# First modulation in column tiles, and smaller pieces of statistics, casts and loads in the attention

### Which function is being tuned?

```python
mod_ctx = (silu(c_ctx) @ w_ada + b_ada)[None, None, :]     # w_ada (1024, 6144)
mod_lat = (silu(c) @ w_ada + b_ada)[:, None, :]
shift1, scale1, gate1, shift2, scale2, gate2 = split(mod, 6)
h = rmsnorm(x, w_norm1) * (1.0 + scale1) + shift1
proj = h @ w_in                                            # q, k, v, u, g
o = diff_attention(q, keys, vals, lam)                     # softmax(s1) - lam * softmax(s2)
glu = u[..., :512] * sigmoid(u[..., 512:])
cv = silu(layernorm(dwconv(glu, w_conv_dw)))               # layernorm over the 512 channels
merged = sigmoid(g1) * (rmsnorm(o) @ w_attn_proj) + sigmoid(g2) * (cv @ w_conv_proj)
x = x + gate1 * (merged @ w_out)
```

### Which lines change?

The first modulation takes the condition as the stationary operand, padded to 32 columns, and moves 128 weight columns at a time into one of four column tiles; the rows that result are copied out and transposed back into columns. The statistics of the convolution take ones as the stationary operand and move the sums in the same four tiles; VectorE picks the diagonal of the 32 equal rows with a mask and reduces it. The cast of w_out goes in 64 pieces beside those of the MLP weights instead of in one. The modulation weights of the attention are loaded in eighths instead of quarters, ahead of the other waiting loads, the first of them in the loop and no longer ahead of it; VectorE's accumulations start 52 steps ahead of their use, three steps apart, instead of 70 and four.

```diff
--- before.py
+++ after.py
@@ -149,6 +149,8 @@
     b.ls = sb("ls", [128, 4], F32)
     b.wa = [sb(f"wa{i}", [128, 8, 512], F32) for i in range(3)]
     b.wa.append(over("wa3", [128, 8, 512], F32))
+    b.scP = sb("scP", [128, 8, 32], F32)
+    b.rowM = [sb(f"rowM{i}", [128, 128], F32) for i in range(4)]
     return b
 
 
@@ -199,6 +201,7 @@
     G.wait_ge(k.setup_pool, 1)
     G.affine_select(out=c.identf[:], in_=c.identf[:], compare_op=ALU.not_equal, fill=1.0,
                     base=0, pattern=[[-1, 128]], channel_multiplier=1).then_inc(k.setup_pool, 1)
+    G.memset(b.scP[:], 0.0)
     G.memset(b.rowsA[:], 0.0).then_inc(k.setup_pool, 1)
     G.memset(c.nhalf[:], -0.5).then_inc(k.setup_pool, 1)
     G.memset(b.rowsW[:], 0.0).then_inc(k.setup_pool, 1)
@@ -258,11 +261,15 @@
     T.wait_ge(k.setup_pool, 3)
     T.transpose(out=p.pa[:, 0:NROWS_A], in_=b.rowsA[0:NROWS_A, :], identity=c.identf[0:NROWS_A, 0:NROWS_A]).then_inc(k.cols_pe, 1)
     T.wait_ge(k.silu_c, 1)
-    pmod = p.pmod[:, 0:32].rearrange("p (j s) -> p j s", s=2)
-    for i in range(4):
+    for i, bank in enumerate((p.pq, p.pk, p.pv, p.pmod)):
         T.wait_ge(k.ld_wa[i], 16)
-        for jj in range(4):
-            last = mm_group(T, pmod[:, i * 4 + jj, :], [(b.wa[i][:, kk, jj * 128:(jj + 1) * 128], c.scT[:, kk, :]) for kk in range(8)])
+        for kk in range(8):
+            for jj in range(4):
+                last = T.matmul(bank[32 * jj:32 * jj + 32, 0:128], lhsT=b.scP[:, kk, :], rhs=b.wa[i][:, kk, jj * 128:(jj + 1) * 128],
+                                start=(kk == 0), stop=(kk == 7), tile_position=(0, 32 * jj), skip_group_check=True)
+        last.then_inc(k.cols_pe, 1)
+        T.wait_ge(k.cols_dve, 3 + i)
+        last = T.transpose(out=p.pa[:, i * 128:(i + 1) * 128], in_=b.rowM[i][:, :], identity=c.identf[:, :])
     last.then_inc(k.mod_mm, 1)
 
 
@@ -280,9 +287,12 @@
     V.tensor_copy(out=c.identb[:], in_=c.identf[:]).then_inc(k.cols_dve, 1)
     V.wait_ge(k.cols_pe, 1)
     V.tensor_copy(out=c.colsA[:], in_=p.pa[:, 0:NROWS_A]).then_inc(k.cols_dve, 1)
+    for i, bank in enumerate((p.pq, p.pk, p.pv, p.pmod)):
+        V.wait_ge(k.cols_pe, 2 + i)
+        V.tensor_copy(out=b.rowM[i][:], in_=bank[:, 0:128]).then_inc(k.cols_dve, 1)
     V.wait_ge(k.mod_mm, 1)
     V.wait_ge(k.cols_dve, 2)
-    pmod = p.pmod[:, 0:32].rearrange("p (j s) -> p j s", s=2)
+    pmod = p.pa[:].rearrange("p (j e) -> p j e", e=32)
     for s in range(2):
         last = V.tensor_tensor(out=c.modT[:, 0:16, s], in0=pmod[:, :, s], in1=c.colsA[:, C_BADA:C_BADA + 16], op=ALU.add)
     last.then_inc(k.mod_sum, 1)
@@ -294,7 +304,7 @@
 
 def p0_vector_late(nc, k):
     V, c, b, p = nc.vector, k.c, k.p0, k.p1
-    V.wait_ge(k.cols_pe, 2)
+    V.wait_ge(k.cols_pe, 6)
     V.tensor_copy(out=c.colsC[:], in_=p.pmod[:, 0:132])
     V.tensor_copy(out=c.colsW[:], in_=p.pmod[:, 256:384]).then_inc(k.cols_dve, 1)
     V.wait_ge(k.ld_lam, 80)
@@ -308,8 +318,9 @@
 def p0_scalar(nc, k):
     S, c, b = nc.scalar, k.c, k.p0
     S.wait_ge(k.cols_dve, 2)
-    S.activation(out=c.scT[:].rearrange("p k s -> p s k"), in_=c.colsA[:, C_CS:C_CS + 16].rearrange("p (s k) -> p s k", s=2),
-                 func=AF.Silu).then_inc(k.silu_c, 1)
+    cs = c.colsA[:, C_CS:C_CS + 16].rearrange("p (s k) -> p s k", s=2)
+    S.activation(out=b.scP[:].rearrange("p k e -> p e k")[:, 0:2, :], in_=cs, func=AF.Silu).then_inc(k.silu_c, 1)
+    S.activation(out=c.scT[:].rearrange("p k s -> p s k"), in_=cs, func=AF.Silu)
 
 
 def lam_scalar(nc, k):
@@ -929,6 +940,7 @@
         G.dma_start(out=k.wup_scr.rearrange("j p k n -> (j p) (k n)")[r * 44:(r + 1) * 44, :],
                     in_=k.w_up.rearrange("j p k n -> (j p) (k n)")[r * 44:(r + 1) * 44, :]).then_inc(k.st_wc, 16)
         G.dma_start(out=k.wdn_scr[r * 44:(r + 1) * 44, :], in_=k.w_down[r * 44:(r + 1) * 44, :]).then_inc(k.st_wc, 16)
+        G.dma_start(out=k.wout_scr[r * 16:(r + 1) * 16, :], in_=k.w_out[r * 16:(r + 1) * 16, :]).then_inc(k.st_wc, 16)
 
     ends = {n + ns - 1: u for u, (_, _, _, ns, _, n) in enumerate(units)}
     conv_end = {side[m][3][-1]: x for x, m in enumerate(convs)}
@@ -954,9 +966,8 @@
             G.wait_ge(k.side_mm, mods[-1] + 1)
             G.dma_start(out=b.wap[:], in_=k.w_attn_proj.rearrange("(k p) n -> p k n", p=128)).then_inc(k.ld_wm, 16)
             G.dma_start(out=b.wcp[:], in_=k.w_conv_proj.rearrange("(k p) n -> p k n", p=128)).then_inc(k.ld_wm, 16)
-            G.dma_start(out=k.wout_scr[:, :], in_=k.w_out[:, :]).then_inc(k.st_wc, 16)
     assert side[stats[-1]][3][-1] + 14 < NSTEP + 16
-    G.wait_ge(k.st_wc, 16 * 129)
+    G.wait_ge(k.st_wc, 16 * 192)
     phase_end(G, k, 2)
 
 
@@ -1009,9 +1020,9 @@
         if x >= 1 and part == 0:
             Y.wait_ge(k.macc_done, 16 * x)
         c0 = 2048 + 512 * x
-        Y.dma_start(out=b.wr[:, 2 * part:2 * part + 2, :],
-                    in_=k.w_ada.rearrange("(k p) n -> p k n", p=128)[:, 2 * part:2 * part + 2, c0:c0 + 512]).then_inc(k.ld_wr, 16)
-        if x in (0, 1, 6, 7) and part == 3:
+        Y.dma_start(out=b.wr[:, part:part + 1, :],
+                    in_=k.w_ada.rearrange("(k p) n -> p k n", p=128)[:, part:part + 1, c0:c0 + 512]).then_inc(k.ld_wr, 16)
+        if x in (0, 1, 6, 7) and part == 7:
             if x >= 1:
                 m = mods[1 if x == 6 else x - 1]
                 Y.wait_ge(k.side_free[m % 2], m // 2 + 1)
@@ -1035,10 +1046,8 @@
         load_h(0, part)
     load_prompt(0)
     load_conv(1)
-    for part in range(4):
-        load_mod(0, part)
     load_prompt(1)
-    later = [("h", 1, part) for part in range(4)] + [("head", 1, part) for part in range(4)]
+    later = [("mod", 0, part) for part in range(8)] + [("h", 1, part) for part in range(4)] + [("head", 1, part) for part in range(4)]
     nx, ng, nm, no = 2, 2, 1, 0
     for n in range(NSTEP + 16):
         if later and n % 2 == 0:
@@ -1063,7 +1072,7 @@
                 Y.wait_ge(k.side_free[m % 2], m // 2 + 1)
                 Y.dma_start(out=k.onT_scr[h, :, q0:q0 + QB], in_=b.onTg[x % 2][:]).then_inc(k.st_on[x % 2], 16)
             elif w[0] in ("row", "col") and nm < 8:
-                later += [("mod", nm, part) for part in range(4)]
+                later[:0] = [("mod", nm, part) for part in range(8)]
                 nm += 1
         for d in range(9, 17, 2):
             if n - d in stat_end:
@@ -1183,8 +1192,9 @@
         elif kind == "stat":
             T.wait_ge(k.cs_done, 10 * (g + 1))
             for i, src in ((0, b.csum), (1, b.csq)):
-                for q in range(4):
-                    last = T.matmul(px[:, 4 * i + q:4 * i + q + 1], lhsT=src[:, q:512:4], rhs=c.onesf[:, 0:1], start=True, stop=True)
+                for jj in range(4):
+                    last = T.matmul(px[32 * jj:32 * jj + 32, 128 * i:128 * i + 128], lhsT=c.onesf[:, 0:32], rhs=src[:, 128 * jj:128 * jj + 128],
+                                    start=True, stop=True, tile_position=(0, 32 * jj), skip_group_check=True)
         elif kind == "row":
             s = p
             if p == 0:
@@ -1325,7 +1335,13 @@
         elif kind == "stat":
             if g >= 1:
                 V.wait_ge(k.ln_step, 6 * g - 4)
-            V.tensor_copy(out=b.cst[:], in_=px[:, 0:8]).then_inc(k.side_free[m % 2], 1)
+                V.wait_ge(k.cn_done, 8 * g)
+            picked = b.lnb[:, 0, 0:256].rearrange("p (a i j) -> p a i j", a=2, j=4)
+            V.tensor_tensor(out=picked, in0=px[:, 0:256].rearrange("p (a i j) -> p a i j", a=2, j=4),
+                            in1=b.mask[:].unsqueeze(1).unsqueeze(3).broadcast_to([128, 2, 32, 4]), op=ALU.mult).then_inc(k.stat_pick, 1)
+            V.wait_ge(k.stat_pick, g + 1)
+            V.tensor_reduce(out=b.cst[:].rearrange("p (a j) -> p a j", a=2), in_=picked.rearrange("p a i j -> p a j i"),
+                            axis=AX.X, op=ALU.add).then_inc(k.side_free[m % 2], 1)
         elif kind == "outT":
             x = outs.index(m)
             if x >= 2:
@@ -1340,7 +1356,7 @@
 
         kk, s = i // 2, i % 2
         if i == 0:
-            V.wait_ge(k.ld_wr, 64 * (x + 1))
+            V.wait_ge(k.ld_wr, 128 * (x + 1))
             if x >= 2:
                 V.wait_ge(k.side_mm, mods[x - 2] + 1)
         a = b.acc[x % 2][:, s, :]
@@ -1355,9 +1371,9 @@
     halves = {n0 + (j + 1) * (ns // 2) - 1: (u, j) for u, (_, _, _, ns, _, n0) in enumerate(units) for j in range(2)}
     mod_at = {}
     for x in range(8):
-        n0 = side[mods[x]][3][0] - 70
+        n0 = side[mods[x]][3][0] - 52
         for i in range(16):
-            mod_at[n0 + 4 * i] = (x, i)
+            mod_at[n0 + 3 * i] = (x, i)
 
     V.wait_ge(k.setup_pool, 7)
     V.tensor_reduce(out=b.mask[:], in_=c.identf[:].rearrange("p (b m) -> p m b", m=32), axis=AX.X, op=ALU.add).then_inc(k.wc_done, 1)
@@ -2057,7 +2073,7 @@
     k.wc_done, k.onb_done, k.row_half, k.row_mm = sem("wc_done"), sem("onb_done"), sem("row_half"), sem("row_mm")
```

(2 more changed lines are left out.)

### What did one profiled run look like?

How to read it: one execution, slowest core, us unless ns; L and a number is a source line. 1 busy time by engine, 2 the same in 40 slices (tenths; PEclk the granted TensorE clock), 3 DMA queues, 4 the chain that set the end, 5 groups by cost and what they waited for, 6 DMA issues and landing times.

```text
span 3531.7 us, 106143 instructions; the slowest of 8 cores (3495.3 to 3531.7 us)
## 1 busy us (share of the span) xinstructions
PE 3313.4 (94%) x41048; PEld 1987.5 (56%) x41048; DVE 1800.1 (51%) x3150; ACT 2143.6 (61%) x3124; POOL 1113.1 (32%) x1253
## 2 busy tenths in 40 slices
PE   7999989998989999899999699989999999999998
PEld 6455556666656666666777544434444444555443
DVE  0555325444434454334334255565676567666655
ACT  1666657776766777677777655454555555455553
POOL 1111002313222331323212266743333333333333
PEclk9999999999999999999999899999999999999999
DMA  9987772434333443623211289972111110111111
GB/s 197 172 160 167 173 171 61 106 92 115 68 87 92 95 105 100 114 66 79 75 51 45 62 289 301 305 235 66 45 40 66 66 54 29 65 50 51 57 54 42
DMA packets 265558, 376.76 MB, mean 107 GB/s; under 512 B 49087, under 2 KB 195355, under 8 KB 263980
## 3 DMA queue, kind: packets, MB, share of 16 engines
q1 hardware_dynamic: 242556, 320.65, 31.6%
q0 software_dynamic: 22512, 49.34, 8.2%
HBM read 287.20 MB, written 134.08 MB: 119 GB/s over the span
## 4 chain that ended last, share of the span: by engine, by line
PE 64%; ACT 12%; issue 9%; POOL 8%; DVE 4%; DMA 2%; SPq 1%; POOLq 0%; ACTq 0%; DVEq 0%
PE pO L1146 10%; PE pD L1867 10%; PE pS L1127 9%; PE pX L1164 9%; POOL actT L1825 6%; ACT PT L1247 6%; PE pM L55 4%; PE pa L55 3%; PE pb L55 3%; ACT ta L1939 2%; ACT ta L1951 2%; PE pX L1175 2%; PE pq L55 2%; PE pk L55 2%; PE pA L55 2%
## 5 line engine op out<-in xcount | busy, mean ns | idle before, releaser
L1247 ACT ACTIVATE PT<-pS 128x1024 bf16<-128x1024 f32 x1152 | 1107.2, 1025 | 408.9 <-PE pS L1127 408.1
L1146 PE MATMUL pO<-Vh,PT 64*128 64x129 bf16 x16384 | 663.2, 220 | 28.8 <-issue 24.3
L1146 PEld LDWEIGHTS pO<-Vh,PT 64*128 64x128 bf16 x16384 | 528.7, 96 | 36.4 <-issue 29.6
L1127 PE MATMUL pS<-qTt,kTh 64*128 64x128 bf16 x8192 | 415.6, 220 | 56.3 <-ACT PT L1247 37.3
L1825 POOL TENSOR_TENSOR actT<-ta,tb 128x510 bf16<-128x510 f32 (+3 forms) x242 | 286.6, 1184 | 459.5 <-ACT ta L1939 383.4
L1867 PE MATMUL pD<-wdn,actT 128*128 128x512 bf16 (+3 forms) x1804 | 399.0, 379 | 4.1 <-POOL actT L1825 3.7
L1127 PEld LDWEIGHTS pS<-qTt,kTh 64*128 64x128 bf16 x8192 | 263.2, 95 | 229.4 <-issue 224.8
L1951 ACT ACTIVATE ta<-pa,colsC 128x510 f32<-128x510 f32 (+3 forms) x242 | 157.0, 649 | 380.8 <-POOL actT L1825 308.0
L2013 DVE SCALAR_TENSOR_TENSOR ta<-pa,colsC,ta 128x510 f32<-128x510 f32 (+3 forms) x484 | 339.1, 701 | 94.0 <-ACT ta L1951 54.3
L2013 DVE SCALAR_TENSOR_TENSOR tb<-pb,colsC,tb 128x510 f32<-128x510 f32 (+3 forms) x484 | 337.7, 698 | 27.3 <-DVE tb L2013 1.4
L1164 PE MATMUL pX<-hTw,wg 128*128 128x512 bf16 x1280 | 341.1, 390 | 3.4 <-issue 2.2
(11 more groups left out here) (199 smaller groups left out, 4689.8 us busy)
## 6 DMA issues: line engine op xcount, KB each, us to landing
xt<-xs SPq DMA_DIRECT2D x40, 512.0 KB, 10.4
g_scr<-gt SPq DMA_DIRECT2D x160, 128.0 KB, 1.8
gr<-g_scr SPq DMA_DIRECT2D x80, 256.0 KB, 7.8
x3t<-xs SPq DMA_DIRECT2D x40, 512.0 KB, 6.8
x_scr<-x1t SPq DMA_DIRECT2D x40, 512.0 KB, 4.3
xh<-x_scr SPq DMA_DIRECT2D x34, 512.0 KB
xc<-gluT_scr SPq DMA_DIRECT2D x128, 135.0 KB, 3.1
wr<-w_ada SPq DMA_DIRECT2D x32, 512.0 KB, 6.8
```

The source lines that it names most:

```text
L1127: last = T.matmul(b.pS[n % 2][:, a, t * 128:(t + 1) * 128], lhsT=keys(u, nt * ss + t)[a * 64:(a + 1) * 64, :], rhs=b.qTt[u % 4][a * 64:(a ...
L1146: last = T.matmul(b.pO[:, r, a * VW:a * VW + 129], lhsT=b.PT[n % 4][64 * r:64 * r + 64, a * 512 + t * 128:a * 512 + (t + 1) * 128], rhs=va ...
L1247: S.activation(out=b.PT[n % 4][:], in_=b.pS[n % 2][:].rearrange("p a q -> p (a q)"), func=AF.Exp, scale=0.125).then_inc(k.exp_done, 1)
```

### How long did it take before?

| | before |
|---|---|
| median of three runs | 3531.48 us |
| lowest, highest | 3528.26, 3638.04 us |
| profiled execution, its own time | 3533.25 us |
| span of the slowest core (cores: 3495.3 to 3531.7) | 3531.7 us |
| busy TensorE | 3313.4 us (94%) |
| busy ScalarE | 2143.6 us (61%) |
| busy VectorE | 1800.1 us (51%) |
| busy GpSimd | 1113.1 us (32%) |
| granted TensorE clock, slowest core | 0.980 |
| GpSimd's DMA queue, share of 16 engines | 8.2% |
| SyncE's DMA queue, share of 16 engines | 31.6% |

### What happened to the run time?

Faster: a run takes 1.7% less time than it did.

| | before | changed |
|---|---|---|
| median | 3529.87 us | 3467.61 us |
| lowest, highest | 3525.48, 3638.04 us | 3465.47, 3476.46 us |
| ratio, 95% interval | | 0.9832 [0.9809, 0.9856] |
| span of the profiled execution, slowest core | 3531.7 us | 3466.8 us |
| mean of the eight cores' spans | 3512.8 us | 3453.7 us |

The change made the kernel faster by 1.7%, 62 us between the medians. The three lower lines say where: 7.3 us at the start, 50.8 us in the attention, 1.0 us behind it. They come from the same rows on each core, since the slowest core is 7 in one trace and 6 in the other.

A forecast was written before the change was run, and what follows sets the result against it. The prediction took TensorE to bound the attention. Gains of 17 (first modulation), 29 (statistics), 14 (modulation weight loads) and 5 us (output-weight cast) sum to 65 us, giving 3467 us, 8 in 10 between 3438 and 3494 us.

The forecast's parts named there:

- the first modulation: Start of the kernel: modulation ends at 40 to 41 us instead of 70.5; 13 to 20 us gained, say 17.
- the convolution's statistics: Attention: ten statistics, each a 3.84 us lump on the chain, shrink to about 0.9 us; 29 us gained.
- modulation weights in the attention: Attention: earlier loads in eighths shorten VectorE's load wait and TensorE's waits for normalised heads; about 14 us gained.
- output weight's cast: Splitting the cast of the output weight gives perhaps 5 us.
- The strongest way to slower: 64 more casts and 64 instead of 32 weight loads hold GpSimd's and SyncE's queues, delaying attention tiles; 3545 us.

### Why was the prediction right in its time, and wrong in how the sum is made up?

The forecast was 3467 us, in a range of 3438 to 3494 us, and the measured median is 3467.6 us, 1.7% below the kernel before with an interval of 1.4 to 1.9%. The time agrees better than its terms do: of the four terms of the sum, 17 us for the first modulation was 10 us too much and 29 us for the convolution's statistics was 11 us too little. That the sum came within 1 us is luck.

**The main cause.** The ten LayerNorm statistics of the convolution give most of the gain. With them alone changed, the attention took 1498.2 us instead of 1538.5 us, 40.3 us less (means over the eight cores), out of 50.8 us that the whole change gave in the attention and 59.1 us in the mean span. The other parts alone gave 10.5 us (modulation weights in the attention), 2.9 us (output weight's cast) and 7.1 us (first modulation). These sum to 60.8 us, near the 59.1 us of the whole. Such stage lengths scatter by about 5 us where the code is the same, and a start of the attention by up to 11 us, so only the first figure stands well clear. A second measure agrees with it: on the chip of these runs the mean of the eight cores' spans was 3520.4 us for the kernel before (eleven runs, 3513.6 to 3527.2 us), and with one part changed 3480.1 us for the statistics (two runs, 3474.2 and 3486.0 us), 3506.5 us for the loads of the modulation weights (six), 3517.9 us for the output weight's cast (two) and 3515.4 us for the first modulation (six). That is 40.3, 13.9, 2.5 and 5.0 us.

**The statistics: right mechanism, too small.** The forecast said TensorE bounds the attention and each statistic is a lump of 3.84 us that would shrink to 0.9 us, 29 us in ten. The lump shrank to 0.58 us, which is 33 us in ten, and the run with the statistics alone gave 40.3 us. What the forecast missed is the price of eight matmuls, taken from bf16 convolution matmuls of 512 columns, and everything that the lump costs behind its own end. Busy times around one statistic in the kernel before (columns as in any such table: the stretch, its length, busy us and instructions of TensorE, weight loads, VectorE, ScalarE and GpSimd, granted clock, DMA share, GB/s):

```profile
658.00:662.00 4.00, 4.00 (x26) 3.97 (x24) 0.85 (x2) 0.37 (x1) 0.00 (x0) 1.00 0.08 22
662.00:664.00 2.00, 2.00 (x22) 0.69 (x20) 1.02 (x3) 1.02 (x1) 1.13 (x5) 0.67 0.02 4
664.00:668.00 4.00, 4.00 (x69) 2.54 (x68) 1.68 (x5) 2.00 (x3) 3.20 (x6) 0.74 0.06 7
668.00:672.00 4.00, 3.81 (x81) 2.69 (x80) 3.58 (x11) 3.38 (x5) 1.26 (x3) 1.00 0.70 113
```

TensorE has a record in every microsecond of 658 to 662 us, in eight fp32 matmuls that each move one column (16 records), and the granted clock is 1.00 there; right behind it the clock is 0.67 and 0.74, a mixture of its two levels 1.2 and 2.4 GHz, and two groups of four 512-column matmuls took 1.57 and 1.53 us on the chain, where the next took 0.97 us. In the changed kernel the stretch from 640 to 658 us around the same statistic has a granted clock of 1.00 throughout:

```profile
646.00:650.00 4.00, 3.23 (x67) 2.00 (x64) 2.14 (x5) 2.36 (x4) 0.43 (x2) 1.00 0.63 183
650.00:654.00 4.00, 3.34 (x77) 2.33 (x75) 2.95 (x8) 2.53 (x3) 2.98 (x7) 1.00 0.45 102
```

This is so almost everywhere: over the ten statistics of all eight cores, the granted clock in the six microseconds behind the lump was 0.69 in the mean and below 0.9 behind 77 of 80; with the statistics alone changed it was 1.00, and below 0.9 behind none. That run's clock over the whole span was 0.986 to 0.989 on the eight cores, where it had been 0.978 to 0.984. So 3.26 us of each 4.0 us is the lump itself, and the lump brings the lower clock with it; that the other 0.8 us is this clock was not isolated by a run. Why the lump itself shrank is shown only in part. In the old form each weight load took 128 fp32 columns and 329 ns, in the new one 32 columns and 108 ns; but the new form also spreads its matmuls over four column tiles, and no run separates the two. The Trainium skill, page "TensorE: Matmul & The Clock Gate", section "LDWEIGHTS (loading the stationary operand)", says that the load's time goes by the number of columns of the stationary operand, whatever the rows; the trace agrees in direction, with 329 and 108 ns for 128 and 32 columns over the same 128 partitions. By that section's formula, the columns divided by 1.2, the two would take about 107 and 27 ns (an estimate); for these fp32 loads the measured times stand instead. No run here varied the rows.

**The first modulation: the steps right, the end too good.** The forecast had the modulation finished at 40 to 41 us instead of 70.5 us; its sum was formed at 41.3 us. It also named the projection weight's landing as the next limit (v from about 70 us; v began at 73.5 us on the slowest core and at 69.5 us in the mean) and put the gain at 17 us. With the whole change it was 7.3 us, of which 4.6 us were there at the fifth tile and the rest lies within the scatter of the stretch behind; with this part alone changed it was between 1.8 and 7.1 us, by which trace of the old start it is compared with. What it left out is a second limit behind the first: SyncE issues 24 small zero-pad stores ahead of the fifth tile of x, 34 us of its time, so that load was issued at 77.8 us, and ScalarE, and through it TensorE, waited for it. On the mean of the cores the changed kernel was 11 us ahead at the second tile's q (84.3 to 73.4 us) and 4.6 us at the fifth's. With the pads moved behind, the fifth tile began 5.8 us earlier and the attention 5.0 us earlier; with half of the weight left out besides, which takes that landing away, the attention began 17.5 us earlier than in the changed kernel. So 24.8 of the first modulation's 29 us come through once both are gone; they were hidden behind the two of them. (The two runs are one profile each, on another chip than the changed kernel's.) TensorE's clock took a part too: with the waits, it was 0.82 to 0.84 over the first 120 us on the eight cores instead of 0.97 to 1.00, and the k and v groups after their waits took 3.34 and 3.21 us, where a group of eight takes 1.89 us.

**The modulation weights in the attention: about right.** The forecast gave 14 us; the run with this part alone took 10.5 us off the attention and 13.9 us off the mean span. In the kernel before VectorE waited 18.1 us, to about 1007 us, for a load that SyncE had issued behind the stores of the convolution, and these wait for GpSimd's normalisation:

```profile
1007.10 0.49 DVE L1348 TENSOR_SCALAR macc<-wr,scT 128x512 f32<-128x512 f32 x1 [18.09 <-DMA wr<-w_ada]
```

In the changed kernel no wait of VectorE for such a load is left on any core.

**The cast of the output weight: found and given back.** The forecast gave 5 us. With this part alone the attention ended its last exponential 8.1 us sooner, and the merge began only 2.9 us sooner, counted from the attention's start. Before, the one cast and the two merge weights filled the DMA engines from about 1460 to 1490 us (DMA share 1.12 and 0.85 in the two halves), and TensorE stood still in the middle of a group, 5.98 us in one piece, with nothing to wait for that the profile shows:

```profile
1466.36 0.50 PE L1146 MATMUL pO<-Vh,PT 64*128 64x129 bf16 x11
1472.85 0.48 PE L1146 MATMUL pO<-Vh,PT 64*128 64x129 bf16 x5 [5.98 <-issue]
```

That this is the instruction stream kept waiting behind the casts is argued, not shown. With the output weight's cast split, such idle time between 1440 and 1510 us fell from 9.2 to 4.3 us in the mean of the cores, but the two merge weights still load in one piece each, and no run looked at the fetch itself. At the stage's end GpSimd's sequencer takes 10.22 us instead of 4.58 us to reach the barrier, on all eight cores, in the run of this part alone and in the changed kernel.

**The strongest way to slower** was that some 64 more casts and 32 more loads would hold the queues so that attention tiles arrive late. It did not come about inside the stage: alone, neither part made it longer (10.5 and 2.9 us shorter). What is seen of it is the 5.6 us at the barrier.

### What carries over to other kernels?

When a stage at the start gets 29 us shorter, follow each engine to its next wait before booking the gain: here two loads in a row, a weight landing and a tile of input issued behind stores that nobody needed yet, kept three quarters of it. A lump of matmuls that move one column costs more than its own length when it stands in a stream that TensorE bounds: price it with the granted clock of the stretch behind it, and try the small operand in the stationary place. A big transfer cut into pieces should be judged to the end of the stage, not to the place where its stop was.

### What did the runs show of the hardware that was not expected?

The end of a stage depends on how many casts GpSimd has issued: with 129 of them its sequencer took 4.58 us from its last operation to the barrier, with 192 it took 10.22 us, the same on all eight cores and in every kernel with that many, and in that stretch the profile shows no packet of GpSimd's queue.

A busy share of TensorE near one is no guard against the lower clock: eight one-column fp32 matmuls, busy for the whole 3.84 us, were followed by 0.67 and 0.74 of the clock over six microseconds, and in three other statistics two-microsecond stretches behind the lump stood at 0.50. Over all 80 such lumps of the eight cores the six microseconds behind had 0.69 in the mean; with the sums moving in four column tiles, 0.58 us a statistic, they had 1.00.

TensorE can stop in the middle of a group of matmuls with no semaphore behind it while casts fill the DMA engines: 5.98 and 2.98 us in one case, 11.2 us in three stops on another core. With the cast of the output weight cut into 64 pieces less than half of such time was left in the mean of the cores, 4.3 of 9.2 us.
